# Modulation products of TensorE in four column groups, and the second layer's moved from VectorE into the mixers

**Trace summary.** The page is one execution under the profiler, slowest core; times in us unless marked ns, Lnnn a source line. Parts: engine busy times, 40 slices in busy tenths (PEclk is TensorE's granted clock), DMA queues, the critical chain, the costliest instruction groups (busy, mean ns, idle before and its releaser), DMA issues.

```text
span 2762.3 us, 32433 instructions
## 1 busy us (share of the span) xinstructions
PE 2515.9 (91%) x12361; PEld 2014.9 (73%) x12361; DVE 2080.6 (75%) x2252; ACT 1462.3 (53%) x1534; POOL 18.0 (1%) x29
## 2 busy tenths in 40 slices
PE   7998799977876999999999999999888999978998
PEld 3646577766455888888888888876777887868787
DVE  7886886676775898989898998996766554875554
ACT  2413333433143777777777777764545444544543
POOL 0000000000100000000000000000000000000000
PEclk9997899999887999999999999999999999988999
DMA  8461257743142999999999999995213553503452
GB/s 285 142 191 40 98 206 275 251 157 122 63 153 74 370 354 361 349 355 362 356 361 375 361 361 359 354 345 170 89 47 107 179 187 102 183 1 107 138 183 92
DMA packets 274342, 598.12 MB, mean 217 GB/s; under 512 B 28721, under 2 KB 37247, under 8 KB 273025
## 3 DMA queue, kind: packets, MB, share of 16 engines
q1 hardware_dynamic: 252144, 580.30, 59.1%
q10 hardware_dynamic: 22034, 15.67, 2.0%
HBM read 594.87 MB, written 1.06 MB: 216 GB/s over the span
## 4 chain that ended last, share of the span: by engine, by line
PE 68%; DVE 24%; ACT 4%; issue 2%; DMA 1%; ACTq 1%; DVEq 0%; POOLq 0%
PE PS L215 65%; DVE WL L171 5%; PE PS L237 3%; DVE AR L171 2%; ACT WH L207 2%; DVE MOD L171 2%; DVE WF L171 1%; DVE MW L171 1%; DVE HF L171 1%; DVE H L171 1%; DVE SMALL L182 1%; DVE HTR L171 1%; DVE X L171 1%; DVE H L176 1%; ACT AR L207 1%
## 5 line engine op out<-in xcount | busy, mean ns | idle before, releaser
L171 DVE TENSOR_TENSOR WL<-RG,WH 128x1024 fp32r<-128x1024 f32 (+1 forms) x558 | 919.4, 1648 | 359.6 <-ACT WH L207 325.8
L207 ACT ACTIVATE WH<-RG 128x1024 fp32r<-128x1024 f32 (+1 forms) x558 | 781.8, 1401 | 615.8 <-PE PS L215 562.5
L215 PE MATMUL PS<-WH,HTR 128*128 128x512 f32 (+2 forms) x2856 | 834.3, 390 | 40.5 <-DVE HTR L171 14.2
L215 PEld LDWEIGHTS PS<-WH,HTR 128*128 128x128 f32 x2856 | 538.7, 190 | 153.7 <-DVE HTR L171 15.6
L215 PE MATMUL PS<-WL,HTR 128*128 128x512 f32 (+2 forms) x1428 | 497.1, 387 | 1.0 <-DVE WL L171 0.9
L215 PE MATMUL PS<-WH,ATR 128*128 128x512 f32 x1624 | 455.5, 392 | 17.8 <-DVE WL L171 9.8
L215 PEld LDWEIGHTS PS<-WH,ATR 128*128 128x128 f32 x1624 | 304.7, 189 | 82.3 <-DVE WL L171 16.3
L215 PE MATMUL PS<-MW,HTR 128*128 128x512 f32 x1332 | 330.1, 395 | 1.2 <-DVE MW L171 0.7
L215 PEld LDWEIGHTS PS<-WL,HTR 128*128 128x128 f32 x1428 | 271.5, 190 | 54.8 <-DVE WL L171 2.0
L215 PEld LDWEIGHTS PS<-MW,HTR 128*128 128x128 f32 x1332 | 244.5, 188 | 55.6 <-DVE MW L171 6.8
L171 DVE TENSOR_TENSOR MW<-RG,MW 128x2048 fp32r<-128x2048 f32 x112 | 256.8, 2293 | 12.0 <-DVE ATR L171 0.5
(11 more groups left out here) (230 smaller groups left out, 2013.6 us busy)
## 6 DMA issues: line engine op xcount, KB each, us to landing
RG<-in_moe_w_gate SPq DMA_DIRECT2D x112, 1024.0 KB, 5.7
RG<-in_moe_w_up SPq DMA_DIRECT2D x112, 1024.0 KB, 6.0
RG<-in_moe_w_down SPq DMA_DIRECT2D x112, 1024.0 KB, 6.2
RG<-in_w_ff SPq DMA_DIRECT2D x64, 1024.0 KB, 5.1
RG<-in_mod_w SPq DMA_DIRECT2D x48, 1024.0 KB, 5.2
RG<-in_w_in SPq DMA_DIRECT2D x34, 1024.0 KB, 5.9
RG<-in_w_out SPq DMA_DIRECT2D x16, 1024.0 KB, 5.1
RG<-in_ffn_w_gate SPq DMA_DIRECT2D x14, 1024.0 KB, 5.2
```

The costliest lines, as they stand in the source:

```text
L171: return self.did(lambda: self.e.tensor_tensor(o, a, b, op))
L207: return self.did(lambda: self.e.activation(o, a, f, bias=bias, scale=scale))
L215: return self.did(lambda: self.e.matmul(o, l, r, start=start, stop=stop))
```

**Starting point.**

- time, median of 3 runs: 2761.65 us (2755.59 to 2763.31)
- span of the profiled execution: 2762.3 us
- PE busy: 2515.9 us (91%)
- PE weight loads busy: 2014.9 us (73%)
- VectorE busy: 2080.6 us (75%)
- ScalarE busy: 1462.3 us (53%)
- DMA: 598.12 MB, mean 217 GB/s

**Reference program.**

```python
c_act = jax.nn.silu(c)                                   # 1 x 1024
for layer in range(DEPTH):                               # 2 layers
    mod = c_act @ mod_w[layer] + mod_b[layer]            # 1 x 6144
    sh_m, sc_m, gt_m, sh_f, sc_f, gt_f = jnp.split(mod[:, None, :], N_MOD, axis=-1)
    h = x * (1 + sc_m) + sh_m                            # x: 256 x 1024
    ... h @ w_in, the two mixers (S5 and gated linear attention), @ w_out gives y
    x = _layer_norm(DN_ALPHA * x + (1 + gt_m) * y, ln_mix_g[layer], ln_mix_b[layer])
    h = x * (1 + sc_f) + sh_f
    f = _swiglu(h, ...) if layer % 2 == 0 else _moe_swiglu(h, ...)
    x = _layer_norm(DN_ALPHA * x + (1 + gt_f) * f, ln_ffn_g[layer], ln_ffn_b[layer])
```

**Change tried.** The 1024 rows of mod_w are 8 tiles of 128 rows. The four products of one load now go to four column groups of TensorE: product k writes partitions 32k to 32k+3 of the PSUM bank, with weights of 4 columns, and each of the four has a partial sum over two of the eight tiles. VectorE clears the bank once at the beginning. ScalarE copies all 128 partitions, and a matrix product with a 0/1 matrix (K_SEL, or SELB for the gates) adds the four partial sums, and turns the rows or spreads one row over the 128 partitions. The gates' four blocks of a layer form one group of 64 narrow products, as those of sh and sc do; before they were four times 16 with wide weights. All of the second layer's blocks go this way: the VectorE sums, their clearing and the products that ended them are gone, blocks 0 to 3 are made in the first layer's mixers, and the others in the second's. The mod_w loads move in the ring to match. The orders of the start and of both mixers are new strings.

```diff
-        SUMS = ((0, 2048),), ((2048, 1024), (5120, 1024))
-
-        def plan_sums(i):
-
-            for k in (i % 4 * 2, i % 4 * 2 + 1):
-                row = w["mod_w"][1, k * 128:(k + 1) * 128, :].rearrange("p (a n) -> p a n", a=2)
-                src = (row[:, 0:1, 0:2048], row[:, :, 2048:3072])[i // 4]
-                m = len(SUMS[i // 4])
-                W.plan(("sums", i, k), src, m, 2048 // m, raw=W.raw_added)
-
-
-        SUMS_BY = (), (0,), (1, 2), (3,), (4, 5), (6,), (7,)
+        GATES = (4, 5, 10, 11),
+        MODS = (0, (0, 1, 2, 3)), (0, GATES[0]), (0, (6, 7, 8, 9)), (1, (0, 1, 2, 3)), (1, GATES[0]), (1, (6, 7, 8, 9))
+        MODS_OF = (1, 2, 3), (4, 5)
 
...
-        MODS = (0, 0, 4), (0, 4, 1), (0, 5, 1), (0, 6, 4), (0, 10, 1), (0, 11, 1), (1, 6, 4)
-
         def pe_mod(pe, i):
-            l, n0, m = MODS[i]
+            l, ns = MODS[i]
             pe.wait_ge(silu_v, 0, "c")
-            for n in range(n0, n0 + m):
+            for m, n in enumerate(ns):
                 for ld in W.of["mod", l, n]:
                     yield
-                    if n == n0 and ld.g == 0:
-                        pe.wait_ge(mod_v, i)
+                    if m == 0 and ld.g == 0:
+                        pe.wait_ge(mod_v, 0, "clear" if i == 0 else f"done{i - 1}")
                     pe.wait_ge(W.landed[ld.slot], ld.use)
                     for k in range(4):
-                        c = ld.g + k
-                        if m == 1:
-                            x = pe.mm(PS[:, 3, :], CBC[:, c, :], ld.dst[:, k, :], c == 0, c == 7)
-                        else:
-                            x = pe.mm(PS[0:4, 3, :], CZ[:, c, 3 - n + n0:7 - n + n0], ld.dst[:, k, :],
-                                      n == n0 and c == 0, n == n0 + 3 and c == 7)
+                        x = pe.mm(PS[32 * k:32 * k + 4, 3, :], CZ[:, ld.g + k, 3 - m:7 - m], ld.dst[:, k, :],
+                                  m == 0 and ld.g == 0, m == 3 and ld.g == 4)
                     x.then_inc(W.raw_used)
-            if m == 4:
-                yield
-                pe.wait_ge(mod_a, 0, f"rows{i}")
+            yield
+            pe.wait_ge(mod_a, 0, f"rows{i}")
+            if ns in GATES:
+                for r in range(4):
+                    if r:
+                        yield
+                        pe.wait_ge(mod_v, 0, f"gate{i}{r - 1}")
+                    pe.mm(PS[:, 3, :], SELB[:, r, :], ROW4[:, :], True, True).then_inc(mod_pe, f"gate{i}{r}")
+            else:
                 for j in range(4):
-                    x = pe.tr(PS[:, 3, 4 * j:4 * j + 4], ROW4[0:4, j * 128:j * 128 + 128], KC[0:4, K_ID:K_ID + 4])
+                    x = pe.mm(PS[:, 3, 4 * j:4 * j + 4], ROW4[:, j * 128:j * 128 + 128], KC[:, K_SEL:K_SEL + 4], True, True)
                 x.then_inc(mod_pe, f"columns{i}")
 
         def a_mod(a, i):
-            l, n0, m = MODS[i]
-            a.wait_ge(*W.of["mod", l, n0 + m - 1][1].raw)
-            a.act(ROW4[0:4, :], PS[0:4, 3, :], ACT.Copy).then_inc(mod_a, f"rows{i}")
+            l, ns = MODS[i]
+            a.wait_ge(*W.of["mod", l, ns[3]][1].raw)
+            a.act(ROW4[:, :], PS[:, 3, :], ACT.Copy).then_inc(mod_a, f"rows{i}")
 
         def v_mod(v, i):
-            l, n0, m = MODS[i]
-            if m == 1:
-                dst = (GTM if n0 < 6 else GTF)[:, n0 % 2 * 512:n0 % 2 * 512 + 512]
-                v.wait_ge(*W.of["mod", l, n0][1].raw)
-                v.wait_ge(gate_in, 2)
-                v.stt(dst, PS[:, 3, :], 1.0, dst, ADD, ADD).then_inc(mod_v)
+            l, ns = MODS[i]
+            if ns in GATES:
+                for r in range(4):
+                    yield
+                    dst = (GTM, GTF)[r // 2][:, r % 2 * 512:r % 2 * 512 + 512]
+                    v.wait_ge(mod_pe, 0, f"gate{i}{r}")
+                    v.wait_ge(gate_in, 2 * l + 2)
+                    v.stt(dst, PS[:, 3, :], 1.0, dst, ADD, ADD).then_inc(mod_v, f"gate{i}{r}" if r < 3 else f"done{i}")
                 return
+            yield
             v.wait_ge(mod_pe, 0, f"columns{i}")
-            a_ = 48 * l + 4 * n0
+            a_ = 48 * l + 4 * ns[0]
             v.tt(MC[:, a_:a_ + 16].rearrange("p (n j) -> p n j", n=4), PS[:, 3, 0:16].rearrange("p (j n) -> p n j", j=4),
-                 MB[:, a_:a_ + 16].rearrange("p (n j) -> p n j", n=4), ADD).then_inc(mod_v)
+                 MB[:, a_:a_ + 16].rearrange("p (n j) -> p n j", n=4), ADD).then_inc(mod_v, f"done{i}")
             v.ts(MC[:, a_ + 8:a_ + 16], MC[:, a_ + 8:a_ + 16], 1.0, None, ADD)
 
-        def a_gate_bias(a):
+        def a_gate_bias(a, l):
             for i, dst in ((2, GTM), (5, GTF)):
-                a.dma(dst, rowb(w["mod_b"][0, i * 1024:(i + 1) * 1024])).then_inc(gate_in)
-
-
-
-        sums_v, sums_in, sums_pe, sums_a = signal("sums_v"), signal("sums_in", by=16), signal("sums_pe"), signal("sums_a")
-        HROW = H[:, :, :].rearrange("p t n -> p (t n)")
-        SUMS_AT = (HROW,), (GTM, ROWT)
-
-        def v_sums_clear(v):
-            for at in (HROW, GTM, ROWT):
-                x = v.ms(at, 0.0)
-            x.then_inc(sums_v, "clear")
-
-        def a_sums_in(a):
-            a.wait_ge(sums_v, 0, "clear")
-            for group, dsts in zip(SUMS, SUMS_AT):
-                for (c, n), at in zip(group, dsts):
-                    a.dma(at[0:1, :], w["mod_b"][1:2, c:c + n]).then_inc(sums_in)
-
-        def v_sums(v, i):
-            g = i // 4
-            v.wait_ge(sums_in, 3)
-            for k in (i % 4 * 2, i % 4 * 2 + 1):
-                ld = W.of["sums", i, k][0]
-                v.wait_ge(W.landed[ld.slot], ld.use)
-                for m, at in enumerate(SUMS_AT[g]):
-                    x = v.stt(at, ld.dst[:, m, :], sm(24 + k, 1), at, MUL, ADD)
-                x.then_inc(W.raw_added)
-
-        def pe_sums(pe, ready):
-
-            pe.wait_ge(*W.of["sums", 3, 7][0].raw)
-            ready()
-            for j in range(16):
-                x = pe.mm(PS[:, 5, j:j + 1], HROW[:, j * 128:(j + 1) * 128], COL[:, 1:2], True, True)
-            x.then_inc(sums_pe)
-
-        def a_sums(a):
-            a.wait_ge(sums_pe, 1)
-            a.act(MC[:, 48:56], PS[:, 5, 0:8], ACT.Copy)
-            a.act(MC[:, 56:64], PS[:, 5, 8:16], ACT.Identity, bias=1.0).then_inc(sums_a)
-
-
-        ROW_SUMS = [(GTM, GTM, h) for h in range(2)] + [(ROWT, GTF, h) for h in range(2)]
-
-        def pe_row_sums(pe):
-            for i, (src, dst, h) in enumerate(ROW_SUMS):
-                yield
-                if i:
-                    pe.wait_ge(sums_v, 0, f"row{i - 1}")
-                pe.mm(PS[:, 3, :], KC[:, K_ONE:K_ONE + 128], src[:, h * 512:(h + 1) * 512], True, True).then_inc(
-                    sums_pe, f"row{i}")
-
-        def v_row_sums(v):
-            for i, (src, dst, h) in enumerate(ROW_SUMS):
-                yield
-                v.wait_ge(sums_pe, 0, f"row{i}")
-                v.ts(dst[:, h * 512:(h + 1) * 512], PS[:, 3, :], 1.0, None, ADD).then_inc(sums_v, f"row{i}")
+                a.dma(dst, rowb(w["mod_b"][l, i * 1024:(i + 1) * 1024])).then_inc(gate_in)
 
 
...
         def pe_mods(pe, l):
-            if l:
-                yield from pe_row_sums(pe)
-                yield
-                pe.wait_ge(sums_v, 0, "row3")
-                yield from pe_mod(pe, 6)
-            else:
-                for i in range(1, 6):
-                    yield from pe_mod(pe, i)
+            for i in MODS_OF[l]:
+                yield from pe_mod(pe, i)
+
+        def a_mods(a, l):
+            for i in MODS_OF[l]:
+                yield
+                a_mod(a, i)
 
         def v_mods(v, l):
-            if l:
-                yield from v_row_sums(v)
-            for i in ((6,) if l else range(1, 6)):
-                yield
-                v_mod(v, i)
-                if i in (3, 6):
+            for i in MODS_OF[l]:
+                yield from v_mod(v, i)
+                if i in (2, 5):
                     v_ln_cols(v, l, 8 * l, 16 + 8 * l, 4)
+                if i == 3:
+                    v_ln_cols(v, 1, 32, 48, 1)
 
```

More of the change, by code:

```diff
@@ L44 @@
 K_HM = K_QM + 4
-K_N = K_HM + 2
+K_SEL = K_HM + 2
+K_N = K_SEL + 4
 def t5_buckets(rel):
@@ L81, in constants @@
     c[r, K_HM + r // 64] = 1.0
+    c[:, K_SEL:K_SEL + 4] = r[:, None] % 32 == np.arange(4)
     return c
@@ L267, in __init__ @@
         self.raw_used = signal(name + "raw_weights_used")
-        self.raw_added = signal(name + "raw_weights_added")
         self.loads, self.parts, self.of, self.raws = [], [], {}, {}
@@ L387 @@
     ("second1", "a"): "xkxkkxxdxkxxkxkxkkxxxxxxxxkxxccxxxxxdxdbdcxxxxccxdcxdxdccbbdcbbdbbcdbbcdbdbcbcddcdbc",
-    ("mixers0", "a"): "gsmbgggssgbgggmgsggsgggggggssssggg",
+    ("mixers0", "a"): "gsmbggssgbmsgsgggggggggggggmggsgssms",
     ("mixers0", "g"): "gggggggggggggg",
-    ("mixers0", "pe"): "mgmmsmsgmgmggmmmmsmggsmmsssmssssssmggmggsssssggssggsgmmssggsggsggggg",
-    ("mixers0", "v"): "bsgmgggmsgsgsssbggmggsggbgggggggmgsbgbgmggsggggggggmgsggggssggsgggggg",
```

(98 more changed lines are left out.)

**Forecast.** The prediction took TensorE's modulation products as the bottleneck of the first mixers, with VectorE and its dependencies remaining after the change. Sum: 2761.65 - 35 - 8 - 15 - 2 = 2702 us, 8 times in 10 between 2668 and 2740.

**Outcome.** Change in run time: +0.89%.

The kernel after the change takes 2784.19 us (median of 4 runs, 2776.24 to 2794.55) and the one before 2762.48 us (2755.59 to 2764.38) on the same chip: a ratio of 1.0089, 95% interval 1.006 to 1.0119. It is slower by about 22 us. The profiled execution was the slowest of the four (span 2792.7 us), so its stages together show more than the median does.

The account below looks back on a forecast made before the run.

Parts of the forecast that it names:

- that the modulation's products filled TensorE in the first mixers: First mixers, 120 to 240 us: 128 products at 0.858 us (110 us) fill TensorE's busy 114.6 of 120 us.
- where 41 were forecast: First mixers: with four column groups at once, 0.215 us per product, three groups of 64 take 41 us.
- not 69: First mixers: 69 us, the saving the forecast did not expect in full; it expected 35 us, with VectorE and its dependencies remaining.
- the saving of 35 and 8 us in the mixers: First mixers save 35 us; second mixers 8 us, as much of TensorE's waiting there is for VectorE.
- Right: the feed-forward: Feed-forward: six VectorE sums of 2.36 us each in the chain and 16 small products go, saving 15 us.
- that four column groups run at once: Modulation products: if four column groups run together, one costs 0.858/4 = 0.215 us; no row showed this.
- The forecast's strongest way to slower: Modulation products: groups run one after another, 110 us more less 15, about 2857 us; chance of slower in all 0.07.
- The start, forecast 2 us shorter: Start: a VectorE chain, so making 55 us of products short brings only 2 us.

**Why the prediction was wrong.**

The prediction was 2702 us, faster by 60; measured were 2784 us, slower by 22.

- **The main cause of the outcome: the new orders.** With all of the change but the old interleavings in the start and in both mixers the kernel took 2757.3 us, as much as before (ratio 0.9997, interval 0.9984 to 1.0009); with the new ones 2784.2 us. They cost 27 us (25 by the ratios, each to the kernel before on the same chip). With the start's strings alone put back it was 2775.1 us, so about 9 us come from the start, where VectorE had done 86.7 us of its work by 120 us in place of 93.6. The other 18 come from the mixers: the second took 150.2 us with the new orders and 132.4 us with the old. The prediction had no term for the orders and gave no reason: they stood in it at nothing.
- **The step that failed first: that the modulation's products filled TensorE in the first mixers (110 us of it) and were the bottleneck there.** The term was mis-sized by 1.8. The prediction took 0.858 us for each record, the sum of 91.1 us busy and 73.6 us of "issue" over 192 records. The 73.6 us are idle time of the weight loads, beside which the products ran; the products themselves had 9.9 us of idle time before them. The trace of before has 32 records in 13.90 us, 0.434 us each. The 128 records took 62.8 us of the first mixers, the 64 of the second 28.6 us. With four column groups the 192 records of three groups took 30.0 us in the first mixers, where 41 were forecast. So about 33 us of work went there and not 69. TensorE's other products took 88 us in the first mixers, and they stand in the chain with VectorE's steps.
- **And being busy was not being the limit.** With the three narrow groups of the kernel before put into four column groups and the orders left alone, TensorE's modulation work in the two mixers fell from 63.2 to 43.9 and from 34.1 to 18.5 us, and the kernel got slower by about 14 us (ratio 1.0047, 1.0023 to 1.007), not faster. A copy of 128 partitions and a sum by a product came with the narrow groups; whether these steps or the lower clock (0.933 to 0.943 against 0.951 to 0.959) cost the 14 us was not separated. In the other direction, with all of the products made serial again after the change, 60 and 41 us of work made the two stages only 36 and 16 us longer. So TensorE's work sets part of these stages when it grows, but less of it did not shorten them: the saving of 35 and 8 us in the mixers, argued from TensorE's busy share, did not come with either order. With the old orders and all the narrow products they took 170.0 and 132.4 us, against 159.5 and 130.0 before.
- **What freed time turned into: waits, and a lower clock for the products left.** The mean clock of the first and second mixers was 0.84 and 0.83 before and 0.68 and 0.69 after. After the change there are stretches at half clock, 1.2 of 2.4 GHz, in which TensorE is busy for 86 to 100% of the time. Windows of the kernel after (busy us and count of PE, PEld, VectorE, ScalarE and POOL, then the clock, DMA share, GB/s), and last one of the kernel before, which has such a stretch too:

```profile
146.00:158.00 12.00, 12.00 (x216) 11.06 (x216) 0.69 (x1) 4.18 (x5) 0.00 (x0) 0.50 0.94 282
206.00:230.00 24.00, 20.70 (x75) 16.70 (x75) 14.85 (x20) 0.42 (x1) 0.73 (x1) 0.50 0.00 0
248.00:266.00 18.00, 16.90 (x68) 13.09 (x66) 9.16 (x10) 0.60 (x1) 0.00 (x0) 0.50 0.55 192
688.00:700.00 12.00, 12.00 (x232) 12.00 (x229) 0.65 (x3) 5.06 (x5) 0.00 (x0) 0.50 0.51 191
784.00:802.00 18.00, 18.00 (x75) 16.21 (x75) 10.06 (x12) 0.60 (x1) 0.00 (x0) 0.50 0.03 10
```

```profile
210.00:222.00 12.00, 12.00 (x46) 10.95 (x46) 7.34 (x11) 0.00 (x0) 0.00 (x0) 0.50 0.01 1
```

  In the kernel after waits of TensorE stand ahead of them: 1.7 us before 143.8, 11.1 us before 208.1, 2.7 and 1.9 us before 241.2 and 246.8, 8.0 us before 686.6, 1.4 us before 783.1. All products but the modulation's, the same in number and shape, took 87.7 us in the first mixers before and 101.0 us after, and 65.6 and 83.0 us in the second. One pair of executions fits with this lying on the path: the kernel after and the one with only the start's strings put back have the same mixers in the same order. In one execution these products took 101.0 us and the stage 174.6 us, in the other 90.6 and 164.2: 10.4 us in both. But the clock does not say which kernel is fast: with all narrow products and the old orders the runs had 0.935 to 0.940 and 2757 us, with the new orders 0.930 to 0.939 and 2784 us. The Trainium skill, TensorE: Matmul & The Clock Gate, Part 1, says that the default state of the clock is throttled and that activity releases it; the rows agree in kind. By that page a kernel whose TensorE rests more would be slower per product, which the rows here show as 13 and 17 us.
  A fuller queue gave back nothing that is clear of the noise: with 90 idle products in each of the mixers the clock rose (0.930 to 0.939 before that, 0.944 to 0.949 then) but the median stayed, 2783.6 us; with zero products added to the kernel before with its three narrow groups in column groups the ratio to the kernel before went from 1.0047 to 1.002, with overlapping intervals. So how many us of the whole the clock costs is open.
- **Right: the feed-forward.** 15 us were forecast from VectorE's six steps of 2.36 us in the chain and the 16 small products; the stretch from the first output projection to the second w_in fell from 332.9 to 313.0 us. This gain is there in every kernel without the sums (312.0 to 313.0 us). With the old orders it pays for the start and the first mixers: they stood at 124.8 and 170.0 us against 120.7 and 159.5.
- **Right: that four column groups run at once**, 0.112 us a record against 0.434 in the densest stretch of each. The forecast's strongest way to slower, one group after another with 2857 us, did not happen; the slower outcome came by a way it had not named.
- **The start, forecast 2 us shorter, was 14 us longer.** That it is a VectorE chain fits: cheaper products did not shorten it with the old strings either (123.4 and 124.8 us against 120.7), and the new strings made VectorE wait 10.6 us for TensorE's products there, the old ones 3.6 us.
- **What stays open:** how the 18 us of the mixers' orders divide between longer dependence and lower clock. In the second mixers the products other than the modulation's took 83.0 us with the new orders and 73.6 us with the old, so about 9 of the 18 us there go with the slower products. The rest looks like longer dependence: with idle products and a mean clock of 0.79 the second mixers still took 142.2 us in the new orders, and 132.4 us at 0.75 in the old. In the first mixers single profiles differ by 10 us from one execution to the next, and no order effect can be read.

**What to carry to other kernels.**

A busy share near 100% says that an engine has no room, not that less work shortens the stage: before pricing a saving, find the engine's pieces in the chain of waits and ask which waits would take their place. Where one strand's products fill the gaps of a chain that goes back and forth between two engines, making them four times cheaper can leave the chain as long and the clock lower (here 157.5 us for 159.5, at a clock of 0.77 for 0.84). And an interleaving is a part of the design: when the pieces get new sizes, change sizes and orders in two steps and time each.

**What the runs showed that was not expected.**

- Time follows the mean granted clock of a run within one kernel. In ten runs of the kernel before with three groups in column groups the two fastest took 2759.1 and 2761.1 us at 0.943 and 0.942, the two slowest 2780.8 and 2782.1 us at 0.933 and 0.934. Those ten spread over 23 us, and 13 runs of the kernel before on the same chip over 18. It does not hold between kernels: ten runs with all narrow products and the old orders spread over 8 us at 0.935 to 0.940 and are among the fastest of all, at 2756.2 to 2763.8 us.
- Dense idle products did not keep the clock up in the busy stretch behind them: with idle products added to the kernel after, TensorE went through 9.2 us of them until 208.7 us (clock 1.00), and from 213 to 230 us the score products ran at the half clock, with TensorE busy for 15.8 of the 17 us. In its timeline of TensorE:

```profile
199.49 9.20 PE L217 MATMUL PS<-KC 128*128 128x128 f32 x80 [0.97 <-DVE WF L181]
209.62 1.82 PE L217 MATMUL PS<-WF 64*128 64x128 f32 x14 [0.94 <-DVE WF L173]
...
213.04 3.35 PE L217 MATMUL PS<-WF 64*128 64x128 f32 x14
```

  14 records of one form took 1.82 us and, three us later, 3.35 us. The kernel before has the same step without a wait between: 1.83 us for 14 of them at 207.0 us and 3.35 us at 212.6.
- With the new orders the loads stop for a stretch (1 GB/s from 180 to 210 us after the change); no modulation product runs between 162 and 230 us, so the pieces that empty the ring of mod_w stand late in TensorE's string. TensorE waited 0.3 us for a load of mod_w in the first mixers, so this cost nothing there.
